# A two-unit lag for down, tiles in order of use and a fourth hi/lo buffer in the first feed-forward

**Trace summary.** How to read it: one execution, slowest core, us unless ns; L and a number is a source line. 1 busy time by engine, 2 the same in 40 slices (tenths; PEclk the granted TensorE clock), 3 DMA queues, 4 the chain that set the end, 5 groups by cost and what they waited for, 6 DMA issues and landing times.

```text
span 778.7 us, 8016 instructions; the slowest of 8 cores (753.7 to 778.7 us)
## 1 busy us (share of the span) xinstructions
PE 647.3 (83%) x3006; PEld 526.3 (68%) x3006; DVE 536.3 (69%) x536; ACT 317.5 (41%) x429; POOL 484.6 (62%) x342
## 2 busy tenths in 40 slices
PE   0359686999899985989898988899868988899994
PEld 0359576789788864776676666677547657688883
DVE  4754857476574569678676777866995468877786
ACT  1144242655344421333333222333333364666672
POOL 7697938497666819979598798777397165500000
PEclk9998788999999997999998999989879599888898
DMA  8947263042333364676688688596444009999840
GB/s 258 341 157 219 89 228 116 28 139 78 111 101 115 92 233 162 225 282 195 200 314 285 232 302 270 170 320 204 162 153 145 1 27 318 348 333 349 335 152 27
DMA packets 29676, 152.15 MB, mean 195 GB/s; under 512 B 3859, under 2 KB 3907, under 8 KB 18630
## 3 DMA queue, kind: packets, MB, share of 16 engines
q1 hardware_dynamic: 18438, 112.75, 41.5%
q0 software_dynamic: 11200, 38.89, 15.4%
HBM read 151.10 MB, written 0.52 MB: 195 GB/s over the span
## 4 chain that ended last, share of the span: by engine, by line
PE 47%; DVE 32%; DMA 7%; issue 5%; ACT 4%; POOL 4%; SPq 1%; DVEq 0%; ACTq 0%; POOLq 0%
PE ps L390 14%; PE ps L392 13%; PE ps L391 13%; DVE w_lo L1249 12%; DVE ada_acc L1530 4%; DMA xg<-in_xt 3%; DVE ht L1509 2%; DVE ht L1507 2%; DMA ada<-in_ada_w 2%; DVE res L1492 1%; PE ps L571 1%; DMA ln_b<-in_ln 1%; ACT w_hi L915 1%; DMA acc<-in_ada_b 1%; POOL acc L1760 1%
## 5 line engine op out<-in xcount | busy, mean ns | idle before, releaser
L1249 DVE TENSOR_TENSOR w_lo<-w_raw,w_hi 128x2048 fp32r<-128x2048 f32 (+2 forms) x85 | 226.5, 2669 | 73.4 <-ACT w_hi L915 73.2
L1760 POOL TENSOR_TENSOR acc<-acc,ada_raw 128x1024 f32<-128x1024 f32 x64 | 185.6, 2901 | 30.4 <-DMA acc<-in_ada_b 25.7
L915 ACT ACTIVATE w_hi<-w_raw 128x2048 fp32r<-128x2048 f32 (+2 forms) x89 | 166.3, 1873 | 89.1 <-PE ps L392 84.7
L390 PE MATMUL ps<-w_hi,ht_hi 128*128 128x512 f32 x296 | 129.6, 438 | 23.3 <-DVE w_lo L1249 17.7
L392 PE MATMUL ps<-w_hi,ht_lo 128*128 128x512 f32 x296 | 123.8, 418 | 0.0
L391 PE MATMUL ps<-w_lo,ht_hi 128*128 128x512 f32 x296 | 123.7, 418 | 0.0
L1757 POOL TENSOR_SCALAR ada_raw<-ada_raw,cond 128x1024 f32<-128x1024 f32 x64 | 93.7, 1464 | 18.0 <-DMA ada_raw<-in_ada_w 16.2
L390 PEld LDWEIGHTS ps<-w_hi,ht_hi 128*128 128x128 f32 x296 | 61.5, 208 | 44.8 <-DVE w_lo L1249 20.1
L392 PEld LDWEIGHTS ps<-w_hi,ht_lo 128*128 128x128 f32 x296 | 61.0, 206 | 13.5
L391 PEld LDWEIGHTS ps<-w_lo,ht_hi 128*128 128x128 f32 x296 | 61.5, 208 | 11.6 <-issue 0.3
L390 PE MATMUL ps<-w_hi,ft_hi 128*128 128x512 f32 x132 | 55.3, 419 | 8.6 <-DVE ft_lo L1536 8.5
(11 more groups left out here) (272 smaller groups left out, 1414.9 us busy)
## 6 DMA issues: line engine op xcount, KB each, us to landing
w_raw<-in_w_gu SPq DMA_DIRECT2D x44, 1024.0 KB, 8.1
ada_raw<-in_ada_w POOLq DMA_DIRECT2D x64, 512.0 KB, 4.4
w_raw<-in_w_dn SPq DMA_DIRECT2D x22, 1024.0 KB, 6.6
ada<-in_ada_w SPq DMA_DIRECT2D x16, 512.0 KB, 11.3
w_raw<-in_w_o SPq DMA_DIRECT2D x8, 1024.0 KB, 4.9
ada_raw<-in_ada_w SPq DMA_DIRECT2D x16, 512.0 KB, 5.3
w_raw<-in_w_qkv SPq DMA_DIRECT2D x6, 1024.0 KB, 6.5
xg<-in_xt SPq DMA_DIRECT2D x4, 1024.0 KB, 11.1
```

What stands on the lines that cost most here:

```text
L390: pe.matmul(out, stat[0], mov[0], start=first, stop=False, skip_group_check=True)
L915: act.activation(w_hi[:, SLOT[n], 0:width], land[LAND[n]][:, 0:width], ACT.Copy).then_inc(w_rounded, 1)
L1249: dve.tensor_tensor(w_lo[:, SLOT[n], 0:width], land[LAND[n]][:, 0:width], w_hi[:, SLOT[n], 0:width].bitcast(F32), ALU.subtract).then_inc(w ...
L1760: ins = pool.tensor_tensor(total, total, raw, ALU.add)
```

**Old kernel.**

- median of 3 runs: 778.99 us
- profiled execution, its own time: 780.46 us
- its span, slowest core (core 0): 778.7 us
- spans of the eight cores: 753.7 to 778.7 us
- TensorE matmul busy: 647.3 us, 83%
- VectorE busy: 536.3 us, 69%
- ScalarE busy: 317.5 us, 41%
- GpSimd busy: 484.6 us, 62%
- chain that ended last: PE 47%, DVE 32%, DMA 7%

**Computes.**

```python
mod = (cond @ ada_w[i] + ada_b[i])[:, None, :]
sh_m, sc_m, g_m, sh_f, sc_f, g_f = jnp.split(mod, 6, axis=-1)
...
x = layer_norm(DEEPNORM_ALPHA * x + g_m * y, ln_mix_g[i], ln_mix_b[i])
h = x * (1.0 + sc_f) + sh_f
y = swiglu(h, ffn_w_gate[i], ffn_w_up[i], ffn_w_down[i])   # (silu(h @ gate) * (h @ up)) @ down
x = layer_norm(DEEPNORM_ALPHA * x + g_f * y, ln_ffn_g[i], ln_ffn_b[i])
```

**Modification.** The weight tiles of the first feed-forward are loaded, split and placed in the order in which TensorE uses them, (0,0), (0,1), (1,0), (1,1), down 0, (2,0) and so on, over four hi/lo places in turn. The fourth place is 152 to 160 KiB (hi; res and ht of block 0) and 164 to 172 KiB (lo; res and ht of block 1); its first user waits for xa of the blocks. There are still three landing places. Down runs two units behind gate/up; the splits and the fold evictions move to other points of the engines' programs. The later stages get other place numbers. The modulation sums stay divided between the engines as they were.

```diff
-    for b in range(NF):
-        out += [("w_gu", (0, b, 0), TW, 1), ("w_gu", (0, b, 1), TW, 2), ("w_dn", (0, b), TW, 0)]
+    order = []
     for b in range(NF + 1):
         if b < NF:
+            order += [("w_gu", (0, b, 0)), ("w_gu", (0, b, 1))]
         if b:
+            order += [("w_dn", (0, b - 1))]
+    out += [(name, idx, TW, (1, 2, 0, 3)[m % 4]) for m, (name, idx) in enumerate(order)]
...
+        w_hi = [hi_ring[:, k, :] for k in range(RING)] + [at("w_hi3", [P, TW], F32R, 152)[:]]
+        w_lo = [lo_ring[:, k, :] for k in range(RING)] + [at("w_lo3", [P, TW], F32R, 164)[:]]
...
# TensorE
-                for u in range(nt * NF + 1):
+                for u in range(nt * NF + nt):
...
-                    if u:
+                    if 0 < u <= nt * NF:
                         ff_transposes(u - 1)
                     if u < nt * NF:
                         finish(u, 1, gate_up(u, 1))
-                    if u:
-                        down(u - 1)
+                    if u >= nt:
+                        down(u - nt)
...
# ScalarE, split(n)
                 if before:
                     act.wait_ge(*slot_done(before[-1]))
+                elif SLOT[n] == RING:
+                    act.wait_ge(xa_ok[0], 2)
+                    act.wait_ge(ht_mm[0], 2)
...
# ScalarE, feed_forward
-                    if layer == 0 and t == 1:
-                        split(WT["w_dn", 0, b] + 1)
+                    if layer == 0 and t == 0 and 0 < b < NF:
+                        split(WT["w_dn", 0, b - 1])
                     if u:
                         round_ft(u - 1)
...
-                        if u < 2 * NF - 1:
-                            split(WT["w_dn", 0, b] + 2 * t)
+                        split(WT["w_gu", 0, b + 1, t] if b + 1 < NF else WT["w_dn", 0, b] + t)
...
# VectorE, split(n)
                 dve.wait_ge(w_rounded, n + 1)
+                if n == SLOT.index(RING):
+                    dve.wait_ge(xa_ok[1], 2)
+                    dve.wait_ge(ht_mm[1], 2)
...
# VectorE, feed_forward
                 for u in range(nt * NF + 1):
+                    if layer == 0 and u % 2 == 0 and 0 < u < 2 * NF:
+                        split(WT["w_dn", 0, u // 2 - 1])
                     if u:
                         dve.wait_ge(ft_round, u0 + u)
...
-                    if layer == 0 and t == 1:
-                        split(WT["w_dn", 0, b] + 1)
-                        if 2 < u < 2 * KC + 2:
+                    if layer == 0:
+                        if u - 1 in FOLD_AFTER:
+                            f = FOLD_AFTER[u - 1]
+                            for i in range(2):
+                                fold_out(f, i, ps[:, 4 + GN[0]["F", f, i] % 3, :], gu_free)
+                        if t == 1 and 2 < u < 2 * KC + 2:
                             add_ada1(u - 3)
...
-                        if u < 2 * NF - 1:
-                            split(WT["w_dn", 0, b] + 2 * t)
+                        split(WT["w_gu", 0, b + 1, t] if b + 1 < NF else WT["w_dn", 0, b] + t)
                         if t and 2 <= u < 2 * KC + 2:
                             add_ada1(u - 2)
-                        if u in FOLD_AFTER:
...
```

More of the change, by code:

```diff
@@ L72, in weight_tiles @@
     out += [("w_o", (k,), TW, (0, 1, 2, 0)[k]) for k in range(4)]
-    for b in range(NF):
-        out += [("w_gu", (0, b, 0), TW, 1), ("w_gu", (0, b, 1), TW, 2), ("w_dn", (0, b), TW, 0)]
-    out += [("w_qkv", (k,), TW, (1 + k) % RING) for k in range(6)]
-    out += [("w_o1", (i, k), TW, (1 + 2 * i + k) % RING) for i in range(2) for k in range(2)]
+    order = []
     for b in range(NF + 1):
         if b < NF:
-            out += [("w_gu", (1, b, 0), TW, 2), ("w_gu", (1, b, 1), TW, 0)]
+            order += [("w_gu", (0, b, 0)), ("w_gu", (0, b, 1))]
         if b:
-            out += [("w_dn", (1, b - 1), TW, 1 if b < NF else 2)]
+            order += [("w_dn", (0, b - 1))]
+    out += [(name, idx, TW, (1, 2, 0, 3)[m % 4]) for m, (name, idx) in enumerate(order)]
+    out += [("w_qkv", (k,), TW, (2 + k) % RING) for k in range(6)]
+    out += [("w_o1", (i, k), TW, (2 + 2 * i + k) % RING) for i in range(2) for k in range(2)]
+    for b in range(NF + 1):
+        if b < NF:
+            out += [("w_gu", (1, b, 0), TW, 0), ("w_gu", (1, b, 1), TW, 1)]
+        if b:
+            out += [("w_dn", (1, b - 1), TW, 2 if b < NF else 0)]
     return out
@@ L186, in build @@
         w_raw = at("w_raw", [P, RING, TW], F32, 0)
-        w_hi = at("w_hi", [P, RING, TW], F32R, 24)
-        w_lo = at("w_lo", [P, RING, TW], F32R, 48)
+        hi_ring = at("w_hi", [P, RING, TW], F32R, 24)
+        lo_ring = at("w_lo", [P, RING, TW], F32R, 48)
         ada_raw = at("ada_raw", [P, 2, D], F32, 72)
@@ L394, in wt @@
             def wt(n, lo, hi):
-                return w_hi[:, SLOT[n], lo:hi], w_lo[:, SLOT[n], lo:hi]
+                return w_hi[SLOT[n]][:, lo:hi], w_lo[SLOT[n]][:, lo:hi]
             def need_w(n):
@@ L913, in split @@
                     act.wait_ge(*slot_done(before[-1]))
+                elif SLOT[n] == RING:
+                    act.wait_ge(xa_ok[0], 2)
+                    act.wait_ge(ht_mm[0], 2)
                 width = W[n][2]
-                act.activation(w_hi[:, SLOT[n], 0:width], land[LAND[n]][:, 0:width], ACT.Copy).then_inc(w_rounded, 1)
+                act.activation(w_hi[SLOT[n]][:, 0:width], land[LAND[n]][:, 0:width], ACT.Copy).then_inc(w_rounded, 1)
             def round_h(g):
@@ L1248, in split @@
                 dve.wait_ge(w_rounded, n + 1)
-                dve.tensor_tensor(w_lo[:, SLOT[n], 0:width], land[LAND[n]][:, 0:width],
-                                  w_hi[:, SLOT[n], 0:width].bitcast(F32), ALU.subtract).then_inc(w_split, 1)
+                if n == SLOT.index(RING):
+                    dve.wait_ge(xa_ok[1], 2)
+                    dve.wait_ge(ht_mm[1], 2)
+                dve.tensor_tensor(w_lo[SLOT[n]][:, 0:width], land[LAND[n]][:, 0:width],
+                                  w_hi[SLOT[n]][:, 0:width].bitcast(F32), ALU.subtract).then_inc(w_split, 1)
             def rotate(x1, x2, cos, sin, out1, out2, tmp):
@@ L1558, in feed_forward @@
                             split_ht(1, 0, 2)
-                        if u < 2 * NF - 1:
-                            split(WT["w_dn", 0, b] + 2 * t)
+                        split(WT["w_gu", 0, b + 1, t] if b + 1 < NF else WT["w_dn", 0, b] + t)
                         if t and 2 <= u < 2 * KC + 2:
                             add_ada1(u - 2)
-                        if u in FOLD_AFTER:
-                            f = FOLD_AFTER[u]
-                            for i in range(2):
-                                fold_out(f, i, ps[:, 4 + GN[0]["F", f, i] % 3, :], gu_free)
                     else:
@@ L1738, in split @@
                 pool.wait_ge(w_rounded, n + 1)
-                pool.tensor_tensor(w_lo[:, SLOT[n], 0:W[n][2]], land[LAND[n]][:, 0:W[n][2]],
-                                   w_hi[:, SLOT[n], 0:W[n][2]].bitcast(F32), ALU.subtract).then_inc(w_split_pool, 1)
+                pool.tensor_tensor(w_lo[SLOT[n]][:, 0:W[n][2]], land[LAND[n]][:, 0:W[n][2]],
+                                   w_hi[SLOT[n]][:, 0:W[n][2]].bitcast(F32), ALU.subtract).then_inc(w_split_pool, 1)
             def load_ada(s):
```

**After the run.** The edit cost 2.0% of the run time.

The changed kernel takes 792.27 us (median of 4 runs, 790.28 to 793.15), the kernel before 778.87 us in the same comparison. The ratio is 1.0203, 95% interval 1.0154 to 1.0253: about 2% slower. The spans of the eight cores in the profiled execution are 772.1 to 790.0 us (753.7 to 778.7 before).

A forecast was written before the change was run, and what follows sets the result against it. TensorE was taken as the first feed-forward's main load, held up some 21 us by VectorE. Losing 26 to 33 us, regaining 12 to 17 and up to 4 more, gave about 10 us slower: 789 us, range 774 to 801.

The forecast's parts named there:

- Late unit 2: First feed-forward: unit 2 ends near 355 to 362 us instead of 329, 26 to 33 us late, its split awaiting xa.
- the 350 to 357 forecast: GpSimd, not slowed by the waiting VectorE and ScalarE, was to finish the second xa at 350 to 357 us.
- 5.0 for the split and half a unit: After the second xa, 2.3 us for the split and 2.7 us for the half unit until unit 2 ends.
- Waits that come back: TensorE in the first feed-forward regains 12 to 17 of some 21 us spent waiting for split weights and ft_lo.
- up to 4 more: Up to 4 us more regained because GpSimd runs ahead and stops contending near the end of the stage.
- The loop that was to stay: Gate/up's end, next odd tile's hi and lo halves, modulation step, down-tile split, down: keeps unregained waits not lost to clock.
- The sum: Whole kernel: 26 to 33 us lost, 12 to 17 and up to 4 regained, about 10 us slower, 789 us.
- The other side: Strongest way not to be slower: GpSimd frees the buffer by 345 us, all 21 us of waits vanish, about 774 us.

**Why the prediction was right, and where its sizes were off.**

**The main cause.** The fourth hi/lo buffer is laid over res and ht, which GpSimd still reads for xa; its first user is the fourth tile of the stage, and that tile had to wait until GpSimd had finished xa of both blocks. TensorE stood still for 31.2 us on the slowest core, and unit 2 came 28.6 us later on the mean of the cores. With only the order on GpSimd changed, so that xa comes first, and one fold (TensorE's adding up of one of GpSimd's modulation sums) moved a slice later, the kernel takes 0.9905 times the time before (0.985 to 0.996) where the changed kernel beside it takes 1.0184 times. Put alone into the kernel before, the same wait makes it 802.0 and 805.4 us beside 771.0 and 780.4. So the wait accounts for the whole loss. With the wait gone the stage is shorter than before, 211.9 us against 227.3 (on another chip), so the rest of the change is a gain there.

**Late unit 2, forecast 26 to 33 us.** Measured 28.6 us. The forecast rested on GpSimd doing its passes in 2.4 us instead of 4.3 once VectorE stands still. It did: each took 2.34 us, and the second xa was ready at 347.8 us, ahead of the 350 to 357 forecast, where it was 368.5 before. From there to the end of unit 2 it took 8.4 us, where the forecast had 5.0 for the split and half a unit, and some 2 of the 3.4 us more are ten matmuls at the lower clock. The two misses have opposite signs, so it is in part luck that the delay came out inside its range. The Trainium skill (SBUF — State Buffer, section on the two separate sides) says that VectorE and GpSimd share a port pair as an exclusive lock, which a two-input operation on SBUF and a GpSimd operation that reads SBUF take in turn, the loser blocked fully; by that rule an uncontended GpSimd pass has one length only. The trace agrees, here in the kernel after. GpSimd:

```profile
415.05 2.86 POOL L1772 TENSOR_TENSOR acc<-acc,ada_raw 128x1024 f32<-128x1024 f32 x1 [2.73 <-DMA acc<-in_ada_b]
...
421.14 4.32 POOL L1772 TENSOR_TENSOR acc<-acc,ada_raw 128x1024 f32<-128x1024 f32 x1
```

VectorE:

```profile
411.35 3.12 DVE L1261 TENSOR_TENSOR w_lo<-w_raw,w_hi 128x2048 fp32r<-128x2048 f32 x1 [0.98 <-ACT w_hi L925]
...
414.39 1.27 DVE L1542 SCALAR_TENSOR_TENSOR ada_acc<-ada_raw,cond,ada_acc 128x1024 f32<-128x1024 f32 x1
415.59 4.47 DVE L1261 TENSOR_TENSOR w_lo<-w_raw,w_hi 128x2048 fp32r<-128x2048 f32 x1
...
420.65 2.54 DVE L1261 TENSOR_TENSOR w_lo<-w_raw,w_hi 128x2048 fp32r<-128x2048 f32 x1
```

TensorE's first matmul of down behind it:

```profile
420.11 0.79 PE L397 MATMUL ps<-w_hi,ft_hi 128*128 128x512 f32 x1 [2.58 <-DVE w_lo L1261]
```

The split at 415.59 meets the GpSimd pass that ends at 417.91, and ends 2.15 us behind it, nearly its length alone (2.29). The GpSimd pass at 421.14 meets the split that ends at 423.19, and ends 2.27 us behind that.

**Waits that come back, forecast 12 to 17 of 21 us, and up to 4 more.** Measured 15.6 us between unit 2 and unit 21 for both together. ft_lo left the list of waits, as said. The loop that was to stay is there: ScalarE's hi half, the lo half, a modulation step, the split of the down tile, down. In the lines above the two splits and the step take VectorE from 411.35 to 420.06, and down starts at 420.11. Outside the long wait TensorE still waits about 10 us in the stage (41.0 less 31), where it waited 24.0 before, so 14 of the 15.6 us are waits. With xa first and one modulation step of each slice moved out of that loop the waits for w_lo were 5.2 us, against 12.0 with xa first alone; but waits for GpSimd's sums at the folds rose from 3.2 to 12.7 us.

**The sum, forecast 10 us slower and 789 us.** Measured 13.4 slower and 792.3. The step that was mis-sized is the sum of regained time: taken together, waits and contention, it was set near 19 us, and 15.6 came. In part that can be the granted clock, 0.895 between units 5 and 21 against 0.932 before: when the changed kernel ran again at 0.974, the time from unit 2 to unit 21 was 190.1 us instead of 193.9. The sum also had no term for the clock behind the idle stretch, where ten matmuls ran at the 1.2 GHz level, some 2 us that are part of the 28.6. The Trainium skill (TensorE: Matmul & The Clock Gate, section on the clock gate) has TensorE fall to 1.2 GHz when idle; the trace agrees, with starts 0.43 us apart after the wait and 0.23 later.

**The other side.** An escape was seen if GpSimd freed the buffer by 345 us and all waits vanished, with 774 us. It freed it at 347.8, almost that early, but about 10 us of waits stayed.

**What stays open.** With xa first and the first fold where it was, the time was 782.8 us (776.3 to 785.8) beside 771.0 and 780.4 for the kernel before, so no gain, though its stage was 9 us shorter than the old one's; its granted clock between units 5 and 21 was 0.88 in the mean, against 0.97 in the version with the fold later. It isn't a property of the kernel alone: in that one execution cores 2 and 3 had 0.81 and 0.82, and cores 6 and 7 0.96 and 0.97. What sets it wasn't found. Also, the version with the fold later wins some 15 us in the stage over the kernel before (211.9 against 227.3, on another chip) and only some 7 in time. On its chip it took 233.9 us behind the stage, where the changed kernel took 227.9. TensorE waited 28.1 us there, in the mean of the cores, against 19.8, and 5.4 against 1.5 of them were for weight tiles whose lo half GpSimd makes. So GpSimd, which has the same work beside a shorter stage, can account for some 4 of the 6 us; no run isolated it.

**What to carry to other kernels.**

When a new buffer is laid over memory of an earlier stage, find in the trace when its last reader ends, and which use of the buffer comes first: here the reader was the slowest engine's least urgent work, placed behind 35 us of sums, and the fourth tile of the stage needed the place. A deeper ring and a longer lag pay only if the first round can start; moving the last read ahead of work that nobody waits for yet, and the first fold a slice later, turned 1.8% slower into 1% faster. And an engine that isn't on the critical path becomes so when it holds a buffer, then when the stage around it gets shorter.

**What the runs showed of the hardware.**

A GpSimd pass over 128x1024 with two inputs takes 2.34 us while VectorE is idle and 4.3 us when it meets a split, a split 2.3 us alone and up to 4.5 us; a stalled VectorE so makes GpSimd faster, and the same list of passes ended at 347.8 us instead of 368.5; some 4 of these 20.7 us are transfers that GpSimd no longer waited for. In the six runs behind the first comparison, on two chips, the first 300 us ran at a granted clock of 0.85 to 0.87, against 0.92 to 0.94 in that comparison, and the stage began some 9 us later: such runs are compared by stages and with partners measured beside them.
